# A two-layer hybrid decoder trunk on one core: token tile 0 taken through to the expert mixer ahead of tile 1

## The chip, the core and the metric

The kernel runs on one core of one Trainium2 chip. The metric is the device time of one execution in microseconds. Everything is float32 except a few masks.

## What is computed

Two layers (DEPTH = 2) over 256 tokens of width 1,024. Cut to what matters:

```python
cs = silu(c)
for l in range(2):
    sh1, sc1, g1, sh2, sc2, g2 = split(cs @ ada_w[l] + ada_b[l], 6)     # 1024 x 6144
    h = rmsnorm(x, norm1_g[l]) * (1 + sc1) + sh1
    p_conv, p_rwkv, p_q, p_kv, p_gate = split(h @ w_in[l])
    mix = concat(conv_mixer(p_conv), rwkv_mixer(p_rwkv), nsa_mixer(p_q, p_kv, p_gate))
    x = x + g1 * (mix @ w_out[l])
    h2 = rmsnorm(x, norm2_g[l]) * (1 + sc2) + sh2
    # PEER: 8 heads; each token picks 16 of 16,384 experts in each head
    q = h2 @ wq;  s1, s2 = q halves against 128 keys each
    top 16 of s1, top 16 of s2, top 16 of their 256 sums -> expert ids e, softmax weights gw
    act = gelu(sum(u[e] * h2)) * gw
    x = x + g2 * sum(act * v[e])
out = rmsnorm(x, final_g)
```

Each token needs 128 rows of u and 128 rows of v in each layer, 4 KB each: 537 MB are gathered in all.

## The kernel before, in words

The 256 tokens are T = 2 tiles of 128. The five engines each have a queue in program order, and meet through semaphores. A layer is one block. Its first part, the mixer, goes like this.

*Weights.* SyncE (SP) loads the matrices as chunks of 1,024 x 512 (2 MB, as two halves of 1 MB), in the order of CHUNKS, into two ring slots (w_in, compression, w_out, three of peer_wq), two "early" slots in scratch (six of the eight late ada_w chunks and the first of peer_wq) and a spare place. load_chunk (L376) waits until the chunk two places before has been used.

*Modulation.* For an ada_w chunk TensorE takes K_PE = 3 of the eight row blocks directly, against a broadcast of silu(c) (L1293), and VectorE sums the other five into one (reduce_chunk, L840 to L846), which TensorE adds (L1298) together with ada_b (L1303, four products by identity columns). For an early chunk VectorE sums all eight. The result stands as a [128, 512] broadcast, which ScalarE copies to `mod`. gain_and_scale (L824) and normed (L830, L833) then form h token by token, and transposes_h (L1281) turns it to channels.

*Mixer.* w_in products (L1323, L1333), the convolution on VectorE (L887), the low-rank products, the compression of keys and values (L1374), the bonus and token transposes (L1381, L1392), compressed scores (L1417), pairs (L1450) and their masks (L1001). Then comes the part that SCHEDULE orders for all four engines alike: the inversion of triangular blocks in six levels (level, join: L1461), the recurrence over four chunks of 64 tokens (solve, chunk, update), 16 attention units (attend(k), turn(k); units 0 to 7 are tile 0, 8 to 15 tile 1), the late modulations (mod) and the group norms (mean, variance, scaled). Then both tiles' output products (L1665), residual (L1154, L1155), norm and transposes.

*Experts.* For each head h queries (L1689) and key scores (L1697) are made for both tiles. choose(t, h) (L1164 to L1204) picks 16 experts of a head in a tile, on VectorE. 32 groups of 8 experts follow, 16 for each tile. GpSimd gathers 128 rows per expert with an indirect DMA (L507), u and v alternately, into rings of eight rows each. VectorE multiplies and sums a u row (L1223), ScalarE applies gelu and makes a diagonal matrix (L785), TensorE adds diag x v to two banks (L1716). A ring slot of u is free once VectorE has consumed it, one of v once TensorE has. GpSimd issues group 0's eight u rows, then u of group g and v of group g - 1 by turns. VectorE does choose(0, h + 1), experts(2h), choose(1, h), experts(2h + 1).

## Time and profile before

| | us |
|---|---|
| median of 3 runs | 2224.74 (2221.69 to 2228.7) |
| profiled execution | 2232.37 |
| its span | 2230.6 |
| PE busy (matmul) | 1727.7 (77%) |
| DVE busy | 1325.4 (59%) |
| ACT busy | 445.0 (20%) |
| POOL busy | 1171.4 (53%) |
| mean granted TensorE clock | 0.949 |
| HBM read | 644.59 MB, 289 GB/s over the span |

Times in a timeline count from the span's start. PE is TensorE's matmuls, PEld its weight loads, DVE VectorE, ACT ScalarE, POOL GpSimd. One float32 product is two MATMUL records. Layer 0 begins at about 7 us and layer 1 at about 1115 us.

### The profile page before, as it was taken

Reading aid. Unit: us, or ns where it says so; the run is one execution under the profiler, and the core shown is the slowest. Engines: PE = TensorE matmul, PEld = TensorE weight load, DVE = VectorE, ACT = ScalarE, POOL = GpSimd, SP = SyncE. Lnnn points to the kernel's source line nnn. Section 1 sums busy time; section 2 is a strip of 40 time slices with the busy share of each in tenths; the row PEclk is TensorE's granted clock in tenths of the full one; section 3 lists DMA queues with packets and bytes.
Section 4 is the critical chain, followed back from the end, with each engine's and each line's share of the span. In section 5 each row is a group of like instructions: output and inputs, shape, how many; then the busy total and the mean of one; then the engine's idle time right before and its main releaser. Section 6 shows DMA issues by size and latency. Waiting matters only on the chain. (4 is left out here: it accounts for less than half of the span.)

```text
span 2230.6 us, 20941 instructions
## 1 busy us (share of the span) xinstructions
PE 1727.7 (77%) x5841; PEld 917.8 (41%) x5841; DVE 1325.4 (59%) x3030; ACT 445.0 (20%) x1028; POOL 1171.4 (53%) x1196
## 2 busy tenths in 40 slices
PE   5999986788776677667779999868887666776776
PEld 3887654344322222222248876534433222222222
DVE  4945558788885444444359555577788754444443
ACT  1132231212122111111111332211222211111111
POOL 2000005777777777777520000067777777777774
PEclk9978998999999999999979799989999999999999
DMA  8650237999999999999887402479999999999997
GB/s 307 241 197 1 76 109 265 336 364 355 346 365 345 348 390 371 352 360 367 299 318 252 156 1 79 151 266 358 351 349 361 361 349 355 365 367 364 366 364 272
DMA packets 210027, 646.66 MB, mean 290 GB/s; under 512 B 19012, under 2 KB 30624, under 8 KB 209952
## 3 DMA queue, kind: packets, MB, share of 16 engines
q0 software_dynamic: 147456, 536.94, 65.1%
q1 hardware_dynamic: 62496, 108.78, 13.9%
q8 instruction: 40, 0.66, 0.1%
q14 instruction: 35, 0.29, 0.0%
HBM read 644.59 MB, written 1.05 MB: 289 GB/s over the span
## 5 line engine op out<-in xcount | busy, mean ns | idle before, releaser
L1716 PE MATMUL bank<-scratch,nsa 128*128 128x512 f32 x2048 | 1017.4, 627 | 409.9 <-DMA scratch<-in_peer_v_dram,idx_cur 349.9
L1223 DVE CUSTOM_DVE_ANT_0 scratch<-scratch,tok 128x1024 f32<-128x1024 f32 x512 | 616.4, 1224 | 501.1 <-DMA scratch<-in_peer_u_dram,idx_cur 497.3
L1716 PEld LDWEIGHTS bank<-scratch,nsa 128*128 128x128 f32 x2048 | 364.6, 195 | 1053.5 <-issue 506.6
L507 POOL DMA_INDIRECT scratch<-in_peer_v_dram,idx_cur x512 | 576.5, 1126 | 156.1 <-issue 135.1
L507 POOL DMA_INDIRECT scratch<-in_peer_u_dram,idx_cur x512 | 548.2, 1071 | 208.3 <-issue 116.0
L785 ACT ACTIVATE nsa<-ident,act_w 128x128 f32<-128x128 f32 x512 | 205.4, 401 | 1081.8 <-PE bank L1716 1054.5
L513 POOL COPY idx_cur<-idx_all 128x8 int32 (+1 forms) x64 | 20.3, 317 | 647.1 <-DVEq L1206 646.8
L1323 PE MATMUL bank<-hT,wring 128*128 128x256 f32 x640 | 144.1, 388 | 0.2 <-DMA wring<-in_w_in_dram 0.2
L1323 PEld LDWEIGHTS bank<-hT,wring 128*128 128x128 f32 x640 | 124.7, 195 | 18.9 <-issue 1.0
L1293 PE MATMUL bank<-wring,cT 128*128 128x512 f32 x72 | 40.5, 697 | 30.2 <-DMA wring<-in_ada_w_dram 30.2
L1665 PE MATMUL bank<-wring,mixT 128*128 128x512 f32 x128 | 56.3, 595 | 5.4 <-DVE mixT L1122 3.7
L1461 PE MATMUL bank<-scratch 128*128 128x128 f32 x448 | 57.3, 287 | 0.6 <-DVE scratch L1032 0.6
L1689 PE MATMUL bank<-hT,wring 128*128 128x256 f32 x256 | 56.6, 379 | 0.0
L1461 PEld LDWEIGHTS bank<-scratch 128*128 128x128 f32 x448 | 54.6, 201 | 2.4 <-issue 2.4
L1689 PEld LDWEIGHTS bank<-hT,wring 128*128 128x128 f32 x256 | 48.1, 191 | 6.2
L692 ACT ACTIVATE tok<-bank,stat 128x128 f32<-128x128 f32 (+1 forms) x64 | 26.4, 416 | 111.7 <-DVE stat L1082 111.7
L887 DVE SCALAR_TENSOR_TENSOR conv<-conv,cols_p 128x256 f32<-128x256 f32 x120 | 47.7, 478 | 0.0
L846 DVE SCALAR_TENSOR_TENSOR tok<-scratch,cT,tok 128x512 f32<-128x512 f32 x56 | 42.1, 752 | 2.0
L779 ACT ACTIVATE gel<-hid 128x8 f32<-128x8 f32 x64 | 13.4, 209 | 147.4 <-DVE hid L1223 147.3
L1223 DVE DVE_READ_ACCUMULATOR2_ANT hid<- 128x1 f32 x512 | 42.0, 82 | 0.0
L1570 PE MATMUL bank<-nsa 64*128 64x256 f32 (+1 forms) x128 | 39.9, 393 | 0.0
L1082 DVE TENSOR_REDUCE stat<-bank 128x2 f32<-128x256 f32 (+1 forms) x32 | 17.8, 557 | 36.7 <-PE bank L1572 36.4
(314 smaller groups left out, 1574.6 us busy)
## 6 DMA issues: line engine op xcount, KB each, us to landing
wring<-in_ada_w_dram SPq DMA_DIRECT2D x24, 1024.0 KB, 7.4
scratch<-in_ada_w_dram SPq DMA_DIRECT2D x24, 1024.0 KB, 10.6
wring<-in_w_in_dram SPq DMA_DIRECT2D x20, 1024.0 KB, 7.3
wring<-in_w_out_dram SPq DMA_DIRECT2D x8, 1024.0 KB, 6.2
wring<-in_peer_wq_dram SPq DMA_DIRECT2D x8, 1024.0 KB, 6.3
scratch<-in_peer_u_dram,idx_cur POOLq DMA_INDIRECT x512, 6.2
scratch<-in_peer_v_dram,idx_cur POOLq DMA_INDIRECT x512, 6.2
scratch<-in_peer_wq_dram SPq DMA_DIRECT2D x4, 1024.0 KB, 7.1
```

The costliest lines, as they stand in the source:

```text
L507: pool.indirect_dma_start(ring[:, k, :], None, table, bass.IndirectOffsetOnAxis(ap=at, axis=0)).then_inc(landed[k], 16)
L785: act.activation(diag[k % 2], ident[:, :], ACT.Copy, scale=act_w[:, b * GROUP + k:b * GROUP + k + 1])\
L846: ins = stt(out=total, in0=weights(i, k), scalar=cT[:, k:k + 1], in1=total, op0=ALU.mult, op1=ALU.add)
L887: ins = stt(out=cval[:, i, :], in0=win, scalar=col(row), in1=cval[:, i, :], op0=ALU.mult, op1=ALU.add)
L1223: dve.tensor_tensor_reduce(out=row, in0=row, in1=tok3[:, t, :], scale=1.0, scalar=0.0, op0=ALU.mult, op1=ALU.add, accum_out=hid[:, b * GRO ...
L1293: ins = mm(to[:, :], cT[:, k:k + 1].to_broadcast([P, P]), weights(i, k), start=(k == 0), stop=False)
L1323: ins = mm(bank[n % 4][:, i * SEQ:(i + 1) * SEQ], weights(ch, k)[:, cols], hT3[:, k, :], start=(k == 0), stop=(k == KC - 1))
L1461: ins = mm(bank[b + j][:, (u % 4) * P:(u % 4 + 1) * P], lhs[:, u, :], rhs[:, u, :] if rhs is not None else ident[:, :], start=True, stop=True)
L1570: mm(bank[k % 2][:, b * n:(b + 1) * n], qT[rows, h // 2, t * P:(t + 1) * P], keys[rows, h // 4, 0:n], start=True, stop=False, skip_group_c ...
L1665: ins = mm(bank[n - B_OUT][:, :], mix3[:, k, t * P:(t + 1) * P], weights(CH_OUT + i, k), start=(k == 4), stop=(k == 3))
L1689: ins = mm(bank[2 + h % 2][:, j * SEQ + t0:j * SEQ + t1], weights(CH_PEER + h // 2, k)[:, c0:c0 + P], hT3[:, k, t0:t1], start=(k == 0), st ...
L1716: ins = mm(bank[2 * t + c][:, :], diag[k % 2], v_ring[:, k, c * 512:(c + 1) * 512], start=False, stop=False, skip_group_check=True)
```

## The change

- Data layout: hT and mixT are stored tile by tile. norm 1 no longer waits for the modulation: x times 1/rms is transposed first, and scale and shift, held as columns in `affine`, are applied in the copies out of PSUM (h1_columns, h_columns). The shifts and scales are made with one-column products. norm2's h is also turned back to token rows for VectorE (transposes_back, tok_copies).
- Late ada_w chunks and the first of peer_wq go through one slot `side` of two halves, which GpSimd asks for (load_side). All eight row blocks of such a chunk are summed by VectorE. K_PE is 2.
- The convolution's group norm and some modulations stand within the w_in part. The pairs stand ahead of the compressed keys and scores.
- SCHEDULE goes on to the layer's end. Tile 0's recurrence output, group norm, output products, norm, queries and first choices stand ahead of most attention units of tile 1; group 0 of the experts stands ahead of tile 1's residual and norm. Queries and scores are made for one tile and head (a job) at a time, with one bank for the scores; a job's scores stand ahead of experts(g) on TensorE, its choice behind experts(g) on VectorE.
- GpSimd's gathers start after both recurrence outputs (y_psum), since their rings lie over the recurrence's tiles. The loops over tile 1's groups on the other engines are written out.

```diff
-CHUNKS = ([("ada_w", i, 1) for i in (2, 3, 0, 1)]
+CHUNKS = ([("ada_w", i, 1) for i in (2, 0, 3, 1)]
-          + [("ada_w", i, 1) for i in range(4, 12)]
+          + [("ada_w", i, 0) for i in range(4, 12)]
-EARLY = range(CH_MOD, CH_MOD + 6)
-EARLY_PLACES = [*EARLY, CH_PEER]
+SIDE_CHUNKS = [*range(CH_MOD, CH_MOD + 8), CH_PEER]
-K_PE = 3
+K_PE = 2
...
+                    def load_side(n):
+                        table, j, _ = CHUNKS[SIDE_CHUNKS[n]]
+                        for half in range(2):
+                            ks = slice(half * KC // 2, (half + 1) * KC // 2)
+                            if n:
+                                pool.wait_ge(side_used[half], n)
+                            of = a[table][L, :, j * 512:(j + 1) * 512].rearrange("l (k p) n -> p (l k) n", p=P)
+                            pool.dma_start(side4[:, ks, :], of[:, ks, :]).then_inc(side_landed[half], 16)
+
+                    load_side(0)
...
+                    for n in range(1, len(SIDE_CHUNKS)):
+                        load_side(n)
...
+                    pool.wait_ge(y_psum, T)
                     for g in range(2):
                         fetch_indices(g, g)
...
+                    def column_products(to, w, c, start, stop):
+                        for q in range(4):
+                            ins = mm(to[:, q:q + 1], w[:, q * P:(q + 1) * P], c, start=start, stop=stop,
+                                     skip_group_check=True)
+                        return ins
...
+                    def score(n):
+                        pe.wait_ge(q_ready, n + 1)
+                        if n == 0:
+                            pe.wait_ge(gn_inv, T + 1)
+                        else:
+                            pe.wait_ge(picked, n)
+                        for i in range(2):
+                            ins = mm(bank[6][:, i * P:(i + 1) * P], peer_q[n % 2][:, i, :], peer_kT[:, i, :],
+                                     start=True, stop=True)
+                        ins.then_inc(keys_scored, 1)
...
+            ("level", 5), ("turn", 8), ("join", 5), ("reduce", 6), ("attend", 9), ("solve", 0), ("turn", 9),
+            ("chunk", 0), ("mod", 6), ("update", 0), ("affine", 0), ("chunk", 1), ("update", 1), ("y", 0),
+            ("mean", 0), ("chunk", 2), ("variance", 0), ("update", 2), ("keys", 0), ("scaled", 0),
+            ("chunk", 3), ("reduce", 7), ("update", 3), ("out_nsa", 0), ("y", 1), ("out", 0), ("add", 0),
+            ("norm", 0), ("mod", 7), ("mean", 1), ("variance", 1), ("attend", 10), ("columns", 0), ("query", 0),
+            ("scaled", 1), ("turn", 10), ("score", 0), ("back", 0), ("choose", 0), ("attend", 11), ("turn", 11),
+            ("query", 1), ("attend", 12), ("turn", 12), ("score", 1), ("attend", 13), ("weights", 0),
+            ("choose", 1), ("turn", 13), ("attend", 14), ("turn", 14), ("attend", 15), ("turn", 15),
+            ("attend", 16), ("turn", 16), ("attend", 17), ("out_nsa", 1), ("out", 1), ("weights", 1),
+            ("experts", 0), ("add", 1), ("norm", 1), ("columns", 1)]
...
+CHOSEN_AT = sorted([(2 * h - 3, 0, h) for h in range(2, PEER_HEADS)] + [(2 * h + 4, 1, h) for h in range(PEER_HEADS)])
```

TensorE, from the end of the attention to the first expert groups. Before (L1665 output products, L1281 transposes of h2, L1689 queries, L1697 scores, L1716 expert rows):

```order
L1589 MATMUL bank<-tok,nsa 64x128 x4
L1665 MATMUL bank<-wring,mixT 128x512 x24
L1281 MATMUL bank<-ident,tok 128x128 x8
L1673 MATMUL bank<-ident,conv 128x128 x2
L1665 MATMUL bank<-wring,mixT 128x512 x8
L1689 MATMUL bank<-hT,scratch 128x128 x16
L1281 MATMUL bank<-ident,tok 128x128 x8
L1697 MATMUL bank<-conv,nsa 128x128 x2
```

The changed kernel at the end of the attention (L1749 output products, here tile 1's; L1804 expert rows; L1368 transposes of h2; L1775 queries; L1786 scores; L1377 transposes back):

```order
L1704 MATMUL bank<-hT,nsa 64x128 x4
L1749 MATMUL bank<-wring,mixT 128x512 x16
L1798 MATMUL bank<-zero_b 128x512 x2
L1804 MATMUL bank<-scratch,nsa 128x512 x16
L1368 MATMUL bank<-ident,tok 128x128 x8
L1775 MATMUL bank<-hT,wring 128x128 x16
L1786 MATMUL bank<-conv,side_total 128x128 x2
L1804 MATMUL bank<-scratch,nsa 128x512 x16
L1377 MATMUL bank<-ident,hT 128x128 x8
```

Tile 0's output products, transposes, first query and scores are gone from here, to a place before attention unit 11; tile 1's transposes (L1368) now stand behind the sixteen products of group 0.

VectorE in the changed kernel, behind the eight rows of group 0 (L1294 weights of the group; L1216, L1217 residual; L850 to L867 norm; L883 columns of h2; L1286 the first row of group 1; in the kernel before, the same residual steps stood ahead of the first choice):

```order
L1294 TENSOR_TENSOR nsa<-nsa,wexp 128x8
L1216 TENSOR_TENSOR work<-bank,gates_b 128x512
L1217 TENSOR_TENSOR x_sb<-x_sb,work 128x512
L1216 TENSOR_TENSOR work<-bank,gates_b 128x512
L1217 TENSOR_TENSOR x_sb<-x_sb,work 128x512
L850 TENSOR_SCALAR stat<-stat 128x1
L851 RECIPROCAL stat<-stat 128x1
L867 TENSOR_SCALAR tok<-x_sb,stat 128x512
L883 TENSOR_SCALAR hT<-bank,affine 128x128 x4
L1286 ISA scratch,nsa<-scratch,tok 128x1024
```

Tile 1's residual, norm and columns moved from before the first choice to between the groups 0 and 1.

## Rows read from the trace of the kernel before

**Rows 1.** The page, DMA queues: packets, MB, share of 16 engines.
```profile
q0 software_dynamic: 147456, 536.94, 65.1%
```

**Rows 2.** Busy time by stretch: stretch and its length, busy by engine, PEclk, DMA share, GB/s.
```profile
49.50:134.70 85.20, 81.99 (x399) 71.66 (x398) 69.44 (x133) 20.96 (x42) 0.00 (x0) 0.98 0.77 268
134.70:184.20 49.50, 45.67 (x250) 39.18 (x251) 21.04 (x46) 8.51 (x18) 0.00 (x0) 0.66 0.22 81
184.20:246.20 62.00, 61.42 (x422) 49.66 (x423) 37.14 (x85) 20.89 (x67) 0.00 (x0) 0.97 0.00 1
246.20:297.60 51.40, 46.86 (x307) 30.99 (x306) 26.95 (x57) 16.74 (x34) 0.00 (x0) 0.93 0.35 123
297.60:346.00 48.40, 43.32 (x176) 26.50 (x177) 27.09 (x60) 7.34 (x14) 0.00 (x0) 1.00 0.38 134
...
361.00:1110.00 749.00, 543.68 (x1233) 217.26 (x1234) 445.32 (x1062) 134.12 (x317) 564.66 (x534) 0.97 0.95 353
```

**Rows 3.** Timeline of POOL: start, us, engine, line, op, [idle before it <- its releaser].
```profile
347.30 1.12 POOL L507 DMA_INDIRECT scratch<-in_peer_u_dram,idx_cur  x1 [1.06 <-issue]
...
362.96 1.16 POOL L507 DMA_INDIRECT scratch<-in_peer_u_dram,idx_cur  x1 [5.60 <-DVE hid L1223]
...
366.69 1.99 POOL L507 DMA_INDIRECT scratch<-in_peer_u_dram,idx_cur  x1 [0.30 <-issue]
...
389.86 0.96 POOL L507 DMA_INDIRECT scratch<-in_peer_u_dram,idx_cur  x1 [0.97 <-POOL idx_cur L513]
...
1100.19 0.94 POOL L507 DMA_INDIRECT scratch<-in_peer_v_dram,idx_cur  x1 [0.31 <-issue]
...
1495.85 0.96 POOL L507 DMA_INDIRECT scratch<-in_peer_u_dram,idx_cur  x1 [0.97 <-POOL idx_cur L513]
```

**Rows 4.** Timeline of PE in layer 0, the same columns.
```profile
49.48 57.50 PE L1323 MATMUL bank<-hT,wring 128*128 128x256 f32 x256
...
134.73 13.13 PE L1374 MATMUL bank<-mixT,wring 128*128 128x45 f32 x64 [3.24 <-DMA wring<-in_nsa_cv_w_dram]
147.66 2.04 PE L1381 MATMUL bank<-work,heads 128*128 128x512 f32 x2
...
184.23 2.02 PE L1461 MATMUL bank<-ident,scratch 128*128 128x128 f32 x16 [1.74 <-DVE scratch L1010]
...
246.25 1.90 PE L1489 MATMUL bank<-scratch 128*128 128x64 f32 x16
...
303.17 17.43 PE L1665 MATMUL bank<-wring,mixT 128*128 128x512 f32 x40 [1.83 <-DVE mixT L1122]
...
402.28 10.79 PE L1716 MATMUL bank<-scratch,nsa 128*128 128x512 f32 x24
```

**Rows 5.** Timeline of DVE: the first choice and the first expert row.
```profile
336.27 0.29 DVE L1164 MAX8 work<-bank 128x8 f32<-128x128 f32 x1
...
345.58 0.23 DVE L1204 TENSOR_SCALAR idx_all<-work,layer_base 128x16 int32<-128x16 f32 x1
...
360.91 1.23 DVE L1223 CUSTOM_DVE_ANT_0 scratch<-scratch,tok 128x1024 f32<-128x1024 f32 x1 [0.20 <-DVE idx_all L1204]
```

**Rows 6.** Groups of instructions: shapes and count | busy us, mean ns | idle before.
```profile
L846 DVE SCALAR_TENSOR_TENSOR tok<-scratch,cT,tok 128x512 f32<-128x512 f32 x56 | 42.1, 752 | 2.0
L1303 PE MATMUL bank<-brow,ident 128*128 128x128 f32 x192 | 28.1, 295 | 0.0
```

**Rows 7.** Busy time by stretch: fourteen groups with choices, fourteen without.
```profile
414.56:744.74 330.18, 250.76 (x612) 109.04 (x610) 244.03 (x677) 68.61 (x150) 252.51 (x238) 0.97 0.96 353
744.74:1066.87 322.13, 223.48 (x453) 77.64 (x454) 143.18 (x243) 48.27 (x127) 244.40 (x240) 0.99 0.98 366
```

**Rows 8.** Waits of DVE from 414 to 745 us: us in total, times, longest.
```profile
DVE work L1164 <- PE bank L1697: 10.2, 5, 2.1
```

**Rows 9.** The page, DMA issues: KB each, median us from issue to landing.
```profile
scratch<-in_ada_w_dram SPq DMA_DIRECT2D x24, 1024.0 KB, 10.6
```

More of the change, by code:

```diff
@@ L1815 @@
[L1815 to L1821 removed]
+MOD_BANK = [7, 5, 5, 3, 2, 3, 6, 7]
```

1148 lines of the change are left out of this document (621 added, 527 removed).

## The prediction

> **What bounds the kernel now.** I read the page's DMA lines first, then busy time by stretch, then the timelines of GpSimd, TensorE and VectorE around the start of the gathers. A layer has two halves. In the second, the software queue that carries the expert rows fills 65.1% of the 16 DMA engines' span [rows 1], and in the gather stretch of layer 0 the DMA share is 0.95 at 353 GB/s [rows 2]: that half is bound by transfers, and no engine change shortens it much. In the first half (mixer, about 346 us) the DMA share falls to 0.00 to 0.38 between 184 and 346 us while PE is busy for 61.4 of 62.0, 46.9 of 51.4 and 43.3 of 48.4 us [rows 2]: a chain over TensorE and VectorE. So only two things count: when the gathers reach their steady pace, and how long they then last.
>
> As the point where the steady pace begins I take the first gather of group 2, for it needs group 1's first row consumed. It is at 389.86 us in layer 0 and at 1495.85 in layer 1 [rows 3]. The last gather of layer 0 is issued at 1100.19 [rows 3], so what follows that point is 710 us. The first gather at 347.30 is not such a point: after eight rows GpSimd sits idle for 5.60 us until VectorE has consumed one [rows 3]. Gathers may start early and gain nothing if the consumer is late. The question for this change is whether that happens.
>
> **The change part by part**, in layer 0's times. Times of the changed kernel are estimates from the rows named.
>
> Start to first w_in product (now 49.48 [rows 4]). The transposes now come ahead of the modulation, and scale and shift go into the PSUM copies, so the two 1.2 us passes over 1,024 columns per tile leave the chain; gains no longer are 0.5 MB broadcasts. Against it, K_PE goes from 3 to 2, one more VectorE step of 0.75 us [rows 6] per chunk, and the 2 MB of GpSimd's first side chunk join the loads. I take -2 us, ends -6 and +6 (the side chunk's 2 MB at the 268 GB/s of the next stretch are 7.8 us).
>
> w_in to the end of the compression (now 49.48 to 147.66 [rows 4]). TensorE runs through. Added to its queue: modulations 0 and 1, each about 1 us of sum product plus 1.17 us of bias products (28.1 us over 24 [rows 6]), the two group-norm products of the convolution (about 1 us each), and modulation 2 as four one-column products. Their price no row shows. The nearest is the compression, 64 records in 13.13 us, 0.2 us each, two records to a float32 product [rows 4]; so 8 records, 1.6 us; bounds 0.4 (the columns alone) and 2.4. Together +8. Removed: the 3.24 us for which the compression waited for its weights [rows 4], for TensorE now arrives later than they do. Net +4.
>
> Compression's end to level 0 of the inversion (now 147.66 to 184.23, 36.6 us at a granted clock of 0.66 over the stretch around it [rows 2, 4]). Out: four early modulations (11 us) and a wait. In: modulations 3, 4 and 5 at 1.6 us, a wait of about 2 us for bonus (ScalarE turns to the compression's sigmoid only after four token copies), and a new wait: after the pair masks VectorE reduces chunk 5, a first step of about 0.5 and seven of 0.75, 5.8 us [rows 6], and TensorE's modulation 5, the compressed keys and the scores stand behind it. The pairs do go ahead of the compression, but the scores follow them and level 0 follows the scores. I get 33.5 us, -3.
>
> Levels (184.23 to 246.25 [rows 4]). Two attention units and two modulations fewer stand in it, but a level's period is set by the chain product, copy, product, add, and a unit mostly fills its gaps. I take 57.5 us: -4.5, ends 0 and -11. Sum so far: -5.5, the solve at 240.7.
>
> Solve to the end of the first choice. Now 246.25 to 345.81, 99.6 us: the recurrence with six units and four modulations (51.4 us [rows 2]), output products for three of four halves (17.43 us for 40 records, 0.436 each [rows 4]), norm, query, choice (336.27 to 345.81, 9.5 us [rows 5]). After: recurrence about 24 us with reductions 6 and 7 inside, output products of tile 0 alone 14 us (32 records), add and norm 5 us, group norm of tile 1, unit 10, columns and query 17 us, the scaled norm of tile 1 (with its square root's table) 5 us, choice 9.5 us. Sum 76.5 us; the choice ends at 317.2, **28.6 us earlier**, and the first gather follows it.
>
> First choice to group 2. Now 44.1 us (345.81 to 389.86). After: VectorE must do units 10 to 15's rest (7 steps at about 3 to 4 us) and choice 1 (9.5 us) before group 0, some 30.5 us, so its first expert row is consumed at 347.7 (now 360.91 [rows 5]). TensorE must do the same units and tile 1's output products (14 us) before group 0's expert rows: these end 48.7 us after the choice, at 366. Then eight rows at 10.79/6 = 1.80 us [rows 4], 14.4 us, if they have landed. Only then come tile 1's squares, root, scaling, transposes and columns (5.3 us, with a table load), because group 0 stands ahead of norm 1 on TensorE and ScalarE, and VectorE stands at columns 1 ahead of group 1. Group 2's first gather is at 366 + 14.4 + 5.3 + 1.2 = 387.
>
> Of the 28.6 us only **2.9** are left. The remaining 6 MB of peer_wq are asked for once tile 1's output is done, about 360 us; at 353 GB/s they take 18 us, but the DMA engines would be idle then anyway: behind the 16 gathers nothing else may be issued until 387. Their cover is that wait; without it they would cost the 18 us.
>
> The gathers. Fourteen groups with choices take 330.2 us, the next fourteen 322.1 [rows 7]: 8 us more. In the first set VectorE waits 10.2 us for scores at L1164 [rows 8]. With the scores one group ahead that wait goes. What is late next is the DMA (share 0.96 there [rows 7]), so the gain lies between 0 and 8; I take 3, since most of VectorE's freed time turns into waiting for rows. Bytes and issue slots per group stay the same.
>
> Sum: 2.9 + 3 = 6 us a layer, 12 us in all. The profiled execution took 2232.4 us (span 2230.6), 7.6 above the median of 2224.7; taken off the median, **2213 us**.
>
> **The rivals.**
>
> (a) The early start is kept in part. If tile 1's output and norm are done before group 0's rows have landed, group 1 follows as soon as its rows are there, and what counts is the first consumed row: 347.7 against 360.9, 13 us a layer, 26 in all: 2198 us. For it: TensorE is not the only limit in that stretch. Against: the queue order, which is certain.
>
> (b) Nothing: start and middle cancel, the gathers are unchanged; 2224 us. For it: DMA share 0.95, and a net front of 3 us is the difference of sums over 340 us. That the moves do less than they say (the side chunk and reduction 5 delay level 0) belongs here.
>
> (c) **Slower: late side chunks.** All eight late ada_w chunks now share one buffer of two halves, so a half is asked for only when the reduction before has left it. Now an early chunk's megabyte lands after 10.6 us in the median, with a buffer of its own [rows 9]. The reductions 1, 2, 3, 4 come about 10 to 13 us apart from the release of the second half to its next use; from about 10 us per half on, each microsecond more is paid three or four times, by VectorE and by TensorE behind it. And GpSimd's own issue varies: 1.99 us for a gather while VectorE runs expert rows back to back, 0.94 otherwise [rows 3]. At 16 us a half the stalls are 3 + 6 + 6 = 15 us a layer; less the 6 gained, 9 a layer: 2243 us. It decides from 12 us a half on.
>
> GpSimd's issue time about doubles under VectorE's back-to-back rows [rows 3], which speaks for (c). The Trainium skill ("SBUF — State Buffer", section "SBUF: two separate sides") states the mechanism: a DMA issued from GpSimd needs descriptors written over a port shared with VectorE, which certain VectorE instructions lock, and it advises to issue from the ACT or SP queue. By that rule moving 18 loads a layer from SP to GpSimd loses, and the way is (c), 2243 us. No row shows such a plain load from GpSimd. "DMA: Bandwidth & Descriptors" (section on the anatomy of one DMA) gives 2.0 us + bytes/436e3 for one from that queue, an estimate of 4.4 us per megabyte when alone, by which (c) would not occur.
>
> **How the numbers follow.** Forecast 0.40 (2202 to 2222), (a) 0.20, (b) 0.17, (c) 0.23. The range goes from 2186, taking in (a) with a better stretch of levels, to 2247 for (c). A measurement of this kernel tells about 0.3%, 7 us, from no change. Faster by more: three quarters of the forecast, (a), a little of (b): 0.53. Slower: (c) and a little of (b): 0.25. Within: 0.22.
>
> **What would show it.** First gather near 318 us; first expert row on VectorE near 348; then GpSimd idle for some 20 us after eight gathers, and once more before 387; group 2's first gather near 387. No wait of VectorE at choices in the gather stretch, and fourteen groups in 327 us. (c) shows as VectorE waiting for side<-in_ada_w, (a) as group 2 before 380. I am wrong if the first choice is not at least 15 us earlier, or if group 0 is not what holds norm 1.

## The result and the profile after

The changed kernel takes **2332.86 us** (median of 4 runs, 2331.21 to 2360.95) beside 2226.72 for the kernel before: 1.0481 times, 95% interval 1.0394 to 1.0568, slower. The forecast was 2213 with a range of 2186 to 2247. The profiled execution is the longest of its runs, 2360.95 us with a span of 2359.2; a second profile of the same kernel, taken with the experiments, has 2325.76 us and a span of 2324.0, near the median. Both are used below.

Marks on GpSimd show where the time went: the copy of a group's indices, and a layer's last gather. Times in layer 1 count from the last gather of layer 0.

| | before | first profile | second profile |
|---|---|---|---|
| layer 0: to group 5's copy | 461.5 | 483.9 | 481.1 |
| group 5's to group 19's | 329.3 | 356.3 | 350.3 |
| group 19's to the last gather | 309.4 | 326.6 | 310.1 |
| layer 1: to group 5's copy | 466.4 | 495.7 | 493.8 |
| group 5's to group 19's | 331.4 | 349.1 | 350.6 |
| group 19's to the last gather | 307.7 | 322.8 | 312.7 |

In the second profile the parts add up to 92.9 us of the 93.4 by which the span grew: **47.0** up to group 5 (19.6 and 27.4), **40.2** in the fourteen groups that hold most of the choices (21.0 and 19.2), 5.7 behind them. In the first the span grew by 128.6; 27 of the 36 us more lie behind group 19's copy, in the groups without choices, where the same engines do the same work (see the last section). The stretch from group 5 to group 19 holds ten choices before the change and eleven after it, of some 9.5 us of VectorE each [rows 5].

The page of the first profile, busy time of the engines and the queue of the gathers, which had 65.1% [rows 1] and now carries GpSimd's 36 side loads too (37.75 MB):

```profile
PE 1760.1 (75%) x6365; PEld 997.3 (42%) x6365; DVE 1338.2 (57%) x3144; ACT 489.8 (21%) x1116; POOL 1258.8 (53%) x1232
...
q0 software_dynamic: 157248, 574.69, 67.7%
```

TensorE and VectorE do little more than before (PE 1727.7, DVE 1325.4); ScalarE is busy for 45 us more, 33 of them in table loads for the exponentials and gelu (62 in place of 36). Most of the time is lost in waits. GpSimd's timeline, answering [rows 3]:

```profile
337.08 1.02 POOL L508 DMA_INDIRECT scratch<-in_peer_u_dram,nsa  x1 [1.00 <-POOL nsa L514]
...
370.07 1.16 POOL L508 DMA_INDIRECT scratch<-in_peer_u_dram,nsa  x1 [23.01 <-DVE nsa L1286]
371.53 1.97 POOL L508 DMA_INDIRECT scratch<-in_peer_v_dram,nsa  x1 [0.30 <-issue]
...
392.09 0.94 POOL L508 DMA_INDIRECT scratch<-in_peer_v_dram,nsa  x1 [0.30 <-issue]
393.04 0.20 POOL L514 COPY nsa<-idx_all 128x8 int32 x1
413.49 1.16 POOL L508 DMA_INDIRECT scratch<-in_peer_u_dram,nsa  x1 [20.26 <-DVE nsa L1286]
```

The two idle stretches of some 20 us are there as forecast, but the first gather is at 337.1 (forecast 318, before 347.3), VectorE's first expert row at 368.0 (forecast 348), and group 2's first gather at 413.5 (forecast 387, before 389.9). The first choice is out 10.2 us earlier than before in layer 0 and some 5 in layer 1, less than the 15 us under which the prediction called itself wrong. TensorE's timeline of layer 0, answering [rows 4], shows where the front fell behind:

```profile
144.84 13.89 PE L1493 MATMUL bank<-scratch,wring 128*128 128x45 f32 x64 [6.22 <-DMA wring<-in_nsa_cv_w_dram]
...
193.56 3.78 PE L1580 MATMUL bank<-ident,scratch 128*128 128x128 f32 x16
...
251.33 2.00 PE L1608 MATMUL bank<-scratch 128*128 128x64 f32 x16
...
259.76 3.67 PE L1622 MATMUL bank<-scratch 128*128 128x64 f32 x16 [5.36 <-ACT scratch L755]
...
373.71 14.00 PE L1749 MATMUL bank<-wring,mixT 128*128 128x512 f32 x32 [0.69 <-ACT mixT L739]
387.55 0.60 PE L1798 MATMUL bank<-zero_b 128*128 128x512 bf16 x2
387.98 8.74 PE L1804 MATMUL bank<-scratch,nsa 128*128 128x512 f32 x20
...
405.24 3.75 PE L1804 MATMUL bank<-scratch,nsa 128*128 128x512 f32 x4 [1.59 <-DMA scratch<-in_peer_v_dram,nsa]
408.79 1.35 PE L1368 MATMUL bank<-ident,tok 128*128 128x128 f32 x8
```

The compression still waits for its weights (6.22 us, where 3.24 stood before) and ends at 158.7, 9 later than forecast. From there to level 0 it is 34.8 us (forecast 33.5), the levels take 57.8 (57.5). Then TensorE waits 5.36 us in the solve. Group 0's v rows take 21.0 us, and tile 1's transposes come right behind them.

The granted clock of TensorE is lower than before: 0.917 in the mean of this profile, 0.949 before. Two stretches of the first profile, columns as in rows 2, the compression and the way from the solve to the first choice:

```profile
144.84:158.73 13.89, 13.89 (x65) 13.89 (x66) 5.56 (x9) 0.00 (x0) 1.50 (x2) 0.50 0.71 257
251.33:335.90 84.57, 55.76 (x317) 38.76 (x316) 41.86 (x108) 18.54 (x37) 3.01 (x5) 0.85 0.15 50
```

The compression runs wholly at the lower level (0.50, that is 1.2 GHz), behind 6.22 us in which TensorE was idle. In the second stretch TensorE is busy for 55.8 of 84.6 us at 0.85, where the kernel before had 0.93 and 1.00 [rows 2].

The groups with choices are read from all three engines, here group 7 in the first profile. TensorE, ScalarE, VectorE:

```profile
492.38 0.61 PE L1786 MATMUL bank<-conv,side_total 128*128 128x128 f32 x4
492.82 3.74 PE L1775 MATMUL bank<-hT,wring 128*128 128x128 f32 x32
499.30 7.13 PE L1804 MATMUL bank<-scratch,nsa 128*128 128x512 f32 x16 [2.74 <-ACT nsa L788]
```

```profile
489.21 0.22 ACT L776 ACTIVATE wexp<-wexp 128x16 f32<-128x16 f32 x1
496.60 0.38 ACT L770 ACTIVATE side_total<-bank 128x256 f32<-128x256 f32 x1 [7.17 <-PE bank L1775]
497.00 1.28 ACT L782 ACT_TABLE_LOAD   x1
498.29 0.21 ACT L782 ACTIVATE nsa<-nsa 128x8 f32<-128x8 f32 x1
```

```profile
498.64 0.17 DVE L1294 TENSOR_TENSOR nsa<-nsa,wexp 128x8 f32<-128x8 f32 x1 [6.16 <-ACT nsa L782]
```

VectorE has consumed its u rows at 492.5. It then stands 6.16 us for gelu (L782), because ScalarE stands 7.17 us for a query (L770), which TensorE makes only behind the v rows of the group before. The page of the first profile, waits over the span (us, times, longest):

```profile
ACT side_total L770 <- PE bank L1775: 218.6, 32, 11.9
DVE nsa L1294 <- ACT nsa L782: 183.7, 64, 11.4
```

Before the change that wait of VectorE was 28.2 us in all.

### The profile page after: what moved, and what is told of

It reads as the page before. It is cut to its first block and busy times, and to the rows that moved or that the text cites. A ratio compares the mean times of both kernels' runs of the same rounds, so it can differ in the third digit from the quotient of the medians.

```text
span 2359.2 us, 21595 instructions
## 1 busy us (share of the span) xinstructions
PE 1760.1 (75%) x6365; PEld 997.3 (42%) x6365; DVE 1338.2 (57%) x3144; ACT 489.8 (21%) x1116; POOL 1258.8 (53%) x1232
## 5 line engine op out<-in xcount | busy, mean ns | idle before, releaser
L1804 PE MATMUL bank<-scratch,nsa 128*128 128x512 f32 x2048 | 1026.3, 636 | 422.7 <-DMA scratch<-in_peer_v_dram,nsa 321.1
L1286 DVE CUSTOM_DVE_ANT_0 scratch<-scratch,tok 128x1024 f32<-128x1024 f32 x512 | 609.0, 1224 | 398.4 <-DMA scratch<-in_peer_u_dram,nsa 393.8
L1804 PEld LDWEIGHTS bank<-scratch,nsa 128*128 128x128 f32 x2048 | 373.9, 198 | 1047.5 <-issue 620.9
L508 POOL DMA_INDIRECT scratch<-in_peer_u_dram,nsa x512 | 584.2, 1141 | 296.0 <-issue 119.7
L508 POOL DMA_INDIRECT scratch<-in_peer_v_dram,nsa x512 | 596.6, 1165 | 156.0 <-issue 146.5
L788 ACT ACTIVATE nsa<-ident,nsa 128x128 f32<-128x128 f32 x512 | 202.2, 401 | 927.6 <-PE bank L1804 905.4
L457 POOL DMA_DIRECT2D side<-in_ada_w_dram x32 | 24.4, 764 | 444.1 <-DVEq L912 409.0
L1429 PE MATMUL bank<-hT,wring 128*128 128x256 f32 x640 | 144.1, 387 | 0.0
L1429 PEld LDWEIGHTS bank<-hT,wring 128*128 128x128 f32 x640 | 124.4, 195 | 19.3 <-issue 1.9
L1294 DVE TENSOR_TENSOR nsa<-nsa,wexp 128x8 f32<-128x8 f32 x64 | 10.8, 168 | 183.7 <-ACT nsa L782 183.7
L907 DVE SCALAR_TENSOR_TENSOR side_total<-side,stat,side_total 128x512 f32<-128x512 f32 x112 | 84.2, 752 | 5.8
L514 POOL COPY nsa<-idx_all 128x8 int32 (+1 forms) x64 | 20.7, 323 | 90.9 <-issue 90.7
L1775 PE MATMUL bank<-hT,wring 128*128 128x128 f32 x512 | 59.9, 275 | 0.0
L1775 PEld LDWEIGHTS bank<-hT,wring 128*128 128x128 f32 x512 | 58.8, 193 | 1.0 <-issue 1.0
L1749 PE MATMUL bank<-wring,mixT 128*128 128x512 f32 x128 | 57.2, 605 | 1.4 <-ACT mixT L739 1.4
L770 ACT ACTIVATE side_total<-bank 128x256 f32<-128x256 f32 x32 | 12.3, 384 | 218.6 <-PE bank L1775 218.6
L1383 PE MATMUL bank<-stat,wring 128*128 128x1 f32 x192 | 43.0, 353 | 5.8 <-DVE wring L907 5.8
L1383 PEld LDWEIGHTS bank<-stat,wring 128*128 128x128 f32 x192 | 42.1, 330 | 6.5 <-DVE wring L907 6.5
## 6 DMA issues: line engine op xcount, KB each, us to landing
wring<-in_peer_wq_dram SPq DMA_DIRECT2D x8, 1024.0 KB, 19.3
```

Source lines behind the costliest of these rows:

```text
L508: pool.indirect_dma_start(ring[:, k, :], None, table, bass.IndirectOffsetOnAxis(ap=at, axis=0)).then_inc(landed[k], 16)
L788: act.activation(diag[k % 2], ident[:, :], ACT.Copy, scale=act_w[:, b * GROUP + k:b * GROUP + k + 1])\
L907: ins = stt(out=total, in0=weights(i, k), scalar=cT[:, k:k + 1], in1=total, op0=ALU.mult, op1=ALU.add)
L1286: dve.tensor_tensor_reduce(out=row, in0=row, in1=tok3[:, t, :], scale=1.0, scalar=0.0, op0=ALU.mult, op1=ALU.add, accum_out=hid[:, b * GRO ...
L1383: ins = mm(to[:, q:q + 1], w[:, q * P:(q + 1) * P], c, start=start, stop=stop, skip_group_check=True)
L1429: ins = mm(by_tile(bank[n % 4], i), weights(ch, k)[:, cols], hT4[:, :, k, :], start=(k == 0), stop=(k == KC - 1))
```

## The experiments

All ratios are to the kernel before, with 95% intervals. As the two profiles of the change differ by 31 us in the gather stretch alone, the single moves are read from stretches of their profiles; their ratios overlap with each other and with the change's. Each move has one profile, and the same stretch of fourteen groups differs by up to 6 us between the two profiles of the change.

**The change once more.** 

> The changed kernel as it is, once more: it gives the spread of the gather stretch from one execution to the next on this chip, beside which the others are read. The first profile took 343.6 and 339.0 us for the fourteen groups without choices, the eight experiments between 320.6 and 341.2, with nothing changed there. Expected: time 2315 to 2340, front as in the first profile (group 2's first gather at 413 in layer 0), the groups with choices 343 to 352, those without 325 to 344. If the front moved by more than 2 us the readings of single moves above would be in doubt.

2322.24 us, 1.0434 (1.0358 to 1.0510). Group 2's first gather is at 410.6, 2.9 earlier than in the first profile, a little more than the 2 us allowed; the wait before it depends on v rows landing. Fronts are compared to about 3 us below. Fourteen groups with choices took 350.3 and 350.6, close to each other; the rest lay within the other executions.

### Is the transfer itself slower?

In the first profile both halves of the gather stretch were slower by 21 us [rows 7], which looked like one uniform cause. Two were tried.

```diff
 rings_aligned (of the change)
-        bias_c = sb("bias_c", 48)
-        affine = sb("affine", 32)
         tok = sb("tok", T * D)
...
         scratch = sb("scratch", 16384)
+        bias_c = sb("bias_c", 48)
+        affine = sb("affine", 32)
```

> The changed kernel with bias_c and affine allocated behind scratch, so that the expert rings begin at byte 110720 of each partition as before the change (a multiple of 128), not at 111040 (a multiple of 64 only). Nothing else moves. Question: why do fourteen groups take 351.4 and 343.6 us where they took 330.2 and 322.1. Theory A (the place of the rings makes the packets of the gathers longer): both sets come back to about 330 and 323, mean packet of 4 KB from 181 to about 175 ns, the time falls by 60 to 80 us against the profiled 2361 (45 to 80 against the median of 2333). Rival B (the written-out loops or the order of the engines' work): both sets stay within 3 us, the time stays at 2327 to 2361. The front (group 2's first gather at 413.5) stays in either case.

2326.34 us, 1.0430 (1.0363 to 1.0497). The two sets of fourteen groups, from group 3's copy to group 17's and from there to group 31's as in the expectation, took 344.1 and 320.6 us in layer 0 and 346.4 and 331.0 in layer 1. Theory A asked for 330 in the first of each pair: refuted.

```diff
 before_shifted (of the kernel before; five small tiles, 320 bytes)
+        cT = sb("cT", KC)
+        idx_cur = sb("idx_cur", NIDX * GROUP, I32)
+        hid = sb("hid", 2 * GROUP)
+        gel = sb("gel", 2 * GROUP)
+        act_w = sb("act_w", 2 * GROUP)
         tok = sb("tok", T * D)
...
```

> The kernel before with 80 floats of small tiles (cT, idx_cur, hid, gel, act_w) allocated ahead of tok, so that the rings move by 320 bytes to 111040. Theory A: fourteen groups go from 330 and 322 to about 345 to 351 and 338 to 343, the time rises by 60 to 80 us to 2285 to 2305. Rival B: no change, 2220 to 2235.

2236.73 us, 1.0053 (1.0007 to 1.0099): 0.5%, far from the 60 to 80 us of theory A.

```diff
 before_unrolled (of the kernel before; the same in VectorE's and TensorE's loop)
-                    with act.Fori(TG // 2, NG // 2) as i:
+                    for i in range(TG // 2, NG // 2):
```

> The kernel before with the loops over tile 1's groups written out on TensorE, ScalarE and VectorE, as the change has them. Theory A: no change (2220 to 2235; fourteen pure groups 322). Rival B, that the code of written-out loops must be fetched beside the gathers and engines stall for it: groups 16 to 31 go from 23.0 to 24.5 us each, +20 to +24 us a layer, 2265 to 2275; the first fourteen groups stay at 330.

2232.96 us, 1.0016 (0.9976 to 1.0056): written-out loops cost nothing that can be measured. In the half without choices most of the first profile's loss is not in the second (in layer 0 327.7 us where the first has 343.6), so most of it is chance. The other half needs a cause of its own.

### ScalarE's order in the groups with choices

```diff
 copies_behind (ScalarE alone, of the change)
+                    order = list(SCHEDULE)
+                    for at in range(SCHEDULE.index(("experts", 2)), len(order) - 1):
+                        if order[at][0] == "experts":
+                            lo = at
+                            while order[lo - 1][0] in ("query", "score"):
+                                lo -= 1
+                            order[lo:at + 1] = [order[at]] + order[lo:at]
-                    for part, i in SCHEDULE:
+                    for part, i in order:
```

> The changed kernel with ScalarE's query copy put behind the diagonals of experts(g), for g from 2 on, where it stands ahead of gelu(g) now; TensorE, VectorE and GpSimd as they are. Theory A: in the groups with choices gelu waits behind the query copy, that for TensorE's query products, and these for the v rows of the group before; VectorE, which has about 10.2 us of choice and 9.2 us of rows in a group, stands 5.4 us for gelu, so its round is 24.8 us, over the 23.5 of the transfers. With the copy behind, the wait at L1294 falls from 79 us in fourteen groups to under 20, the first fourteen groups fall from 344 to 355 us to about 330, and the time by 30 to 45 us to about 2295. Rival B: TensorE is late with the v rows anyway (its queries are split in two and weight loads doubled: 270 busy us in place of 251), then ScalarE's order changes nothing and the first set stays over 343, the time over 2320.

2313.89 us, 1.0375 (1.0297 to 1.0452). The fourteen groups from the fifth to the nineteenth copy, where the second profile of the change has 350.3 and 350.6 us, took 339.3 and 342.0. Waits in that stretch of layer 0, first of the change (second profile), then here:

```profile
ACT side_total L770 <- PE bank L1775: 79.7, 11, 10.0
DVE nsa L1294 <- ACT nsa L782: 67.9, 14, 10.5
```

```profile
DVE scratch L1293 <- DMA scratch<-in_peer_u_dram,nsa: 56.4, 39, 3.0
DVE conv L1228 <- PE bank L1793: 17.8, 10, 4.1
...
DVE nsa L1301 <- ACT nsa L782: 7.9, 14, 1.0
```

The wait for gelu falls from 67.9 to 7.9 us. Of the 60 us the groups get 11: the rest turns into waiting for rows (19.1 to 56.4) and for scores (17.8). So the order of one copy explains about half of the 20 us a layer, and theory A, which asked for about 330 us, holds only in part.

### What holds the front

```diff
 group0_behind (rows: VectorE's u rows and gelu; sums: ScalarE's diagonals and TensorE's v rows)
-            ("experts", 0), ("add", 1), ("norm", 1), ("columns", 1)]
+            ("rows", 0), ("add", 1), ("norm", 1), ("columns", 1), ("sums", 0)]
```

> The changed kernel with the expert rows of group 0 on TensorE and their diagonals on ScalarE put behind tile 1's norm and columns; VectorE's u rows, their gelu and everything else stay in place. If group 0 on TensorE is what holds norm 1 (it stands there from 388.0 to 409.0), the transposes of tile 1 come at about 393, group 1's rows at about 396 and group 2's first gather at about 398 in place of 413.5: 12 to 16 us a layer, 24 to 32 in all, about 2305 beside 2333. Rival: the v rows are the limit, which are issued between 371 and 393 by turns with group 1's u rows; then TensorE's rows of group 0 and 1 end no earlier, GpSimd waits for v slots in place of u slots, and less than 10 us of the time is gained in all.

2311.86 us, 1.0338 (1.0274 to 1.0402). TensorE's timeline:

```profile
376.48 14.00 PE L1757 MATMUL bank<-wring,mixT 128*128 128x512 f32 x32 [0.69 <-ACT mixT L739]
395.21 1.97 PE L1376 MATMUL bank<-ident,tok 128*128 128x128 f32 x8 [4.73 <-DVE tok L875]
...
398.26 14.12 PE L1812 MATMUL bank<-scratch,nsa 128*128 128x512 f32 x32 [0.24 <-ACT nsa L791]
```

The transposes come at 395.2 in place of 408.8 and group 2's first gather at 400.5, so group 0 did hold norm 1. But group 5's copy is only 4.7 us earlier in layer 0 (476.4) and 10.6 in layer 1 (483.2): the 14 us of sums are still to be done, now behind the norm.

```diff
 reduce_behind
-            ("level", 5), ("turn", 8), ("join", 5), ("reduce", 6), ("attend", 9), ("solve", 0), ("turn", 9),
+            ("level", 5), ("turn", 8), ("join", 5), ("attend", 9), ("solve", 0), ("reduce", 6), ("turn", 9),
 side_held
                     for n in range(1, len(SIDE_CHUNKS)):
+                        if n == 4:
+                            chunk_wait(pool, CH_CMP)
                         load_side(n)
```

> The changed kernel with the reduction of late chunk 6 on VectorE put behind attend(9) and solve. Theory: TensorE waits 5.36 us at 254.4 for ScalarE's copy of MV, which stands behind the exponentials of unit 9, which wait for its maximum, which VectorE makes only after the 6.1 us of the reduction. With it behind, that wait goes below 1.5 us, the solve to the first choice shortens by 4 to 5 us, and all of the layer behind it comes 4 to 5 us earlier: 8 to 10 us in all, about 2323. Rival: the modulation 6 then waits for the reduction on TensorE, and the wait only moves: less than 2 us a layer.

2321.73 us, 1.0409 (1.0317 to 1.0500). The chain that it cuts is in the change's rows of VectorE and ScalarE:

```profile
250.05 5.58 DVE L907 SCALAR_TENSOR_TENSOR side_total<-side,stat,side_total 128x512 f32<-128x512 f32 x7
...
257.00 0.68 DVE L1206 TENSOR_REDUCE stat<-bank 128x2 f32<-128x512 f32 x1
```

```profile
257.71 0.47 ACT L731 ACTIVATE tok<-bank,stat 128x256 f32<-128x256 f32 x1 [10.66 <-DVE stat L1206]
...
259.11 0.60 ACT L755 ACTIVATE scratch<-bank 128x512 f32<-128x512 f32 x1
```

With the reduction behind, the solve's third product stands 3.0 us after its first (251.69 and 254.70) where it stood 8.4 (251.33 and 259.76), and the first choice is out 2.9 us earlier in layer 0 (332.9; the change 335.8) and 1.8 in layer 1: some of the 5.4 us is lost again before the choice, and 2 to 3 a layer are left there. Group 5's copy is 3.3 us earlier in layer 0 and 3.9 later in layer 1, so that they last is not shown.

> The changed kernel with GpSimd's fifth side chunk (asked for at 131.3 and 134.6 us, while the compression's weights are on their way) held back until these have landed. Theory: the side chunk shares the DMA engines with the compression's weights, whose second half lands after 15.1 us in place of 10.3; held back, the wait of the compression falls from 6.22 to about 1.5 us and everything behind it is 4 to 5 us earlier, 8 to 10 us in all, about 2323. Rival: the held chunk is late for its reduction and modulation (TensorE waits for it after the compression or at the pairs), and nothing or less than 3 us a layer is left.

2314.42 us, 1.0386 (1.0304 to 1.0468). SyncE and GpSimd in the first profile of the change, then the compression on TensorE with the chunk held:

```profile
129.31 0.37 SPq L399 DMA_DIRECT2D wring<-in_nsa_ck_w_dram  x1
129.72 1.72 SPq L399 DMA_DIRECT2D wring<-in_nsa_cv_w_dram  x1
```

```profile
131.34 0.75 POOL L457 DMA_DIRECT2D side<-in_ada_w_dram  x1 [8.97 <-DVEq L912]
134.60 0.75 POOL L457 DMA_DIRECT2D side<-in_ada_w_dram  x1 [2.51 <-DVEq L917]
```

```profile
139.59 9.67 PE L1495 MATMUL bank<-scratch,wring 128*128 128x45 f32 x64 [0.34 <-DMA wring<-in_nsa_cv_w_dram]
```

The second half of the weights lands after 9.2 us in place of 15.1, the wait falls to 0.34, the compression starts 5.3 us earlier, and it also takes less, 9.67 us in place of 13.89, at a granted clock of 0.74 in place of 0.50:

```profile
139.59:149.26 9.67, 9.67 (x65) 9.67 (x66) 4.33 (x3) 3.49 (x5) 1.49 (x2) 0.74 0.92 333
```

With the wait gone the compression ends 9.5 us earlier, more than the wait was long. Level 0 comes only 6.3 us earlier (187.28), the first choice 5.7 us (layer 0) and 7.5 us (layer 1) earlier than in the second profile, and group 5's copy 3.1 and 5.3. The wait went as the theory said; what reaches the gathers is about what it asked for.

> The changed kernel with all four moves: group 0's sums behind tile 1's norm, query copies behind the diagonals, reduction 6 behind the solve, the fifth side chunk held. If the four causes are separate and add: 21 + 38 + 9 + 9 = 77 us below 2333, 2256. The kernel before is at 2227, so the change would still be slower by 1.3%. If one cause hides another the sum is less, 2270 to 2290. A value under 2240 would mean that the parts help each other.

**2279.60 us**, 1.0223 (1.0151 to 1.0294), which no longer overlaps with the change's 1.0434 (from 1.0358): 43 us below the change's 2322, and 53 below its 2333, where 77 were expected. Group 5's copy is at 467.7 and 480.0 (the change 481.1 and 493.8, before 461.5 and 466.4), the choices take 340.2 and 343.7.

That is less than 77 not because the causes hide each other, but because three of the four gains in that sum were expected ones, and two of them came out smaller. From the profiles, up to group 19's copy and for both layers together, against the second profile of the change: group 0's sums behind the norm 13.8 us, the copies behind 12.9, the reduction behind 4.4, the side chunk held 12.8. These add up to 43.9, and the four moves together give 44.2. Of the 87.2 us that the change lost up to there, 43.0 stay: 19.8 in the two fronts and 23.2 in the groups.

The fronts show what the change does. With the four moves the first choice is out 20.0 us (layer 0) and 14.3 us (layer 1) earlier than in the kernel before, but from there to group 5's copy it takes 26.2 and 27.9 us longer.

### What is left

```diff
 four_moves_thin (SyncE, beside the four moves)
+                            if i > CH_PEER:
+                                to, of = to[:, :, 0:64], of[:, :, 0:64]
                             sp.dma_start(to, of).then_inc(landed, 16)
```

> The four moves, and of the last three chunks of peer_wq only columns 0 to 63 of 512 are loaded, so 0.75 MB in place of 6 MB a layer; the queries use what else lies in the slots, so other experts are chosen. Theory: these 6 MB are asked for at 374 to 397 us, beside the gathers of groups 1 to 3, where they had idle DMA engines before the change (320 to 347 us); at 350 GB/s they cost 15 to 17 us a layer. Without them the first fourteen groups fall from 347 and 352 to about 335 to 338, the time from 2280 to about 2250. Rival: what makes the first set long is TensorE (900 matmuls in place of 612 there) and its score wait; then the time falls by less than 10.

2269.90 us, 1.0209 (1.0139 to 1.0280) beside 1.0223: nothing measurable. Group 5's copy is at 466.8 and 477.7, the choices take 337.7 and 338.0 us, 2.5 and 5.6 less. (The 347 and 352 of the expectation are from group 3's copy to group 17's; there it is 344.7 and 346.0.) Up to group 19's copy that is 11.3 us for both layers; the expected 15 to 17 us a layer are refuted. A megabyte of these loads lands after 19.3 us in the change where it took 6.3, which suggests that it is the loads that wait for the gathers more than the reverse.

```diff
 rows_early (beside copies_behind, reduce_behind and side_held)
-            ("choose", 1), ("turn", 13), ("attend", 14), ("turn", 14), ("attend", 15), ("turn", 15),
+            ("rows", 0), ("choose", 1), ("turn", 13), ("attend", 14), ("turn", 14), ("attend", 15), ("turn", 15),
-            ("attend", 16), ("turn", 16), ("attend", 17), ("out_nsa", 1), ("out", 1), ("weights", 1),
-            ("experts", 0), ("add", 1), ("norm", 1), ("columns", 1)]
+            ("attend", 16), ("turn", 16), ("attend", 17), ("sums", 0), ("rows", 1), ("out_nsa", 1), ("out", 1),
+            ("weights", 1), ("add", 1), ("norm", 1), ("columns", 1)]
```

> Three of the four moves (query copies behind, reduction 6 behind, fifth side chunk held), and in place of the fourth: VectorE takes group 0's u rows ahead of choice 1 and group 1's ahead of tile 1's residual, TensorE takes group 0's v rows ahead of tile 1's output products. Groups 0 and 1 belong to tile 0, so nothing of tile 1 need precede them. Theory: the idle time of the gathers after the first eight (23 us) falls to about 8, group 2's first gather comes at 370 to 376 us in place of 388, 10 us or more a layer earlier, about 2258. Rival: tile 1's output products end 14 us later on TensorE, with them the peer_wq loads and norm 1, and the gathers wait for v slots in groups 2 and 3 instead; then the time stays at 2275 to 2285.

2292.89 us, 1.0302 (1.0224 to 1.0381): not better than four_moves. GpSimd's timeline:

```profile
342.32 1.16 POOL L510 DMA_INDIRECT scratch<-in_peer_u_dram,nsa  x1 [5.01 <-DVE nsa L1303]
369.59 1.16 POOL L510 DMA_INDIRECT scratch<-in_peer_u_dram,nsa  x1 [5.13 <-DVE nsa L1303]
380.84 0.94 POOL L510 DMA_INDIRECT scratch<-in_peer_v_dram,nsa  x1 [10.09 <-PE bank L1821]
...
429.54 1.16 POOL L510 DMA_INDIRECT scratch<-in_peer_u_dram,nsa  x1 [30.16 <-DVE nsa L1303]
```

Group 2's first gather is at 369.6, 20 us ahead of the kernel before, and yet group 5's copy is at 477.5, 16 behind it. The idle time came back as 10.09 and 30.16 us; tile 1's output products (391.9 to 405.8 on TensorE) and norm (transposes at 410.5) are still ahead of group 2's rows. The rival was right in kind: the gathers wait for v slots in group 2, and the time lies even above its 2275 to 2285. An early first gather of group 2 says nothing as long as tile 1's work lies in front of the engines.

```diff
 scores_two_ahead (beside the four moves; score_bank is 3 for odd jobs from 3 on, else 6)
-        SCHEDULE += jobs_at("score", _g) + jobs_at("query", _g + 1)
+    SCHEDULE += jobs_at("score", _g + 1) + jobs_at("query", _g + 2)
```

> The four moves, and the key scores of a job made one more group ahead (behind the v rows of group g-2 on TensorE, not of g-1), by turns in two banks; its query one more group ahead too. Theory: in the change the scores stand ahead of experts(g), but behind the v rows of group g-1, which land as late as VectorE's u rows of g; so VectorE waits for them at each choice (17 to 20 us in fourteen groups with the four moves), more than the 10.2 us before the change. With two groups the wait falls under 3 us, and the fourteen groups from the fifth to the nineteenth copy of the indices, 340 and 344 us with the four moves and 329 to 332 before the change, fall to 330 to 334: the time from 2280 to about 2262. Rival: the doubled weight loads of the queries, which are made for one tile at a time, and the two table loads a group of ScalarE are what is left; then these groups stay over 337 and the time over 2270.

2281.78 us, 1.0259 (1.0185 to 1.0333). VectorE's wait at the choice is gone from the waits of that stretch (14.7 us with four_moves), and the time did not move: the groups took 336.5 and 337.8 (3.7 and 5.9 less), group 5's copy came 5.1 and 4.3 later. Up to group 19's copy the two kernels differ by 0.2 us: what the groups gained, the front lost. The score wait was real and worth next to nothing.

> The five moves together with bias_c and affine behind scratch, so the best version of the change that the experiments point to. The place of the rings gave 1.0430 beside 1.0481 and 1.0434 for the change, and in the kernel before 1.0053 with them shifted: worth 0 to 12 us. Expected 2250 to 2265, so still slower than the kernel before (2227) by 1 to 1.7%. A time within 5 us of the other kernel of this call means that the place of the rings is worth nothing that can be measured.

2290.30 us, 1.0317 (1.0238 to 1.0396), not below scores_two_ahead: the rings' place is worth nothing here, and **no version beats the kernel before**.

```diff
 short_queries (of scores_two_ahead; with stop at the same block)
-                            for k in range(KC):
+                            for k in range(KC if n < 2 else 1):
 no_exp_tables (of scores_two_ahead)
-                        act.activation(wexp[:, cols], wexp[:, cols], ACT.Exp).then_inc(wexp_exp, 1)
+                        act.activation(wexp[:, cols], wexp[:, cols], ACT.Copy).then_inc(wexp_exp, 1)
```

> scores_two_ahead with the queries of jobs 2 to 15 made from one of the eight row blocks only (the rest of the product is left out, so other experts are chosen). It takes 3.3 us of TensorE's 3.7 us per query away, and the doubled weight loads with it. If TensorE's queries are what keeps the fourteen groups from the fifth to the nineteenth copy at 336.5 and 337.8 us beside 329 to 332 before the change, they fall to 330 or below and the time to about 2268. If they stay within 2 us, TensorE is not their cause.

2275.30 us, 1.0179 (1.0099 to 1.0258). The groups took 340.7 and 339.2, not less: TensorE's queries are not what is left there. Group 5's copy did come 6.8 and 10.0 us earlier (465.9 and 474.3), which suggests that the front does pay for them.

> scores_two_ahead with the exponential of the experts' weights left out (a copy in its place), so ScalarE loads no table for it and none back for gelu: 2.6 us less of ScalarE in each group with a choice. If ScalarE's table loads are the cause of what is left, the fourteen groups fall from 336.5 and 337.8 to about 330 and the time to about 2268; if not, they stay within 2 us.

2295.51 us, 1.0264 (1.0192 to 1.0336). 347.2 and 343.6, even 10.7 and 5.8 more than with the tables, which nothing here explains: not ScalarE's tables either. **Open**: in scores_two_ahead, with every wait that was found in them gone, these fourteen groups still take about 7 us a layer more than before, hardly more than the 6 us between two profiles of one kernel. That they lie in the transfers is only argued by exclusion. The larger part is the front, 11.3 and 17.8 us a layer; that it is tile 1's work behind the first choice is what group0_behind, rows_early and short_queries point to, and no run removes it.

## Why the prediction was wrong

It forecast 12 us gained and the change lost 106. Point by point, in its own steps, for layer 0 in the first profile:

- **Start to the first product** (-2): 50.8 us where 49.5 was [rows 4], +1.3, within its ends. The column products cost 0.22 us a record (3.55 us for 16), close to the 0.2 taken from the compression.
- **To the compression's end** (+4, 149.7): 158.7. TensorE reaches the compression 7.1 us later than before, 5.8 of them behind the first product, where 8 were forecast. But the step "Removed: the 3.24 us for which the compression waited for its weights [rows 4], for TensorE now arrives later than they do" failed: the wait is 6.22. The weights are asked for when TensorE leaves their slot, so they move with it; and the side chunk, asked for 2 us later, shared the DMA engines with them. side_held shows the second part: 6.22 to 0.34 us, and with it the compression takes 4.2 us less.
- **To level 0, levels** (-3, -4.5): 34.8 and 57.8 beside 33.5 and 57.5. Right within 1.3 us.
- **Solve to the first choice** (76.5): 84.6 us from the solve to the copy of group 0's indices, 8.1 more. The terms that the step lists add up to 74.5, not 76.5, so the estimates were short by 10. The step left out that reduction 6 stands ahead of unit 9's maximum, and behind that ScalarE's copies for the solve. reduce_behind shows 5.4 us of wait there, of which 2 to 3 come back at the choice. The rest is open. It was priced at the pace of the kernel before, whose stretch has a granted clock of 0.93 to 1.00 [rows 2], and ran at 0.85; what that costs no run separates.
- **First choice to group 2** (70): 77.6, where the kernel before takes 43.8. The mechanism, group 0 holding norm 1, was right (group0_behind). Mis-sized were the eight v rows, 14.4 taken and 21.0 measured; TensorE waits for the last ones to land (2.12 and 1.59 us), which are issued by turns with group 1's u rows. The errors of the steps so far are 3.3 (+1.3 in place of -2), 5.8, 1.3, 0.3, 8.1 and 7.8 us; together they are the 26.5 us between 387 and 413.5. For the change itself the yardstick held: group 2 is 23.6 us late and group 5 22.4. For its variants it did not: group 2's first gather is no start of a steady pace. group0_behind moved it by 10 us and group 5 by 4.7; rows_early moved it 20 us ahead of the kernel before and lost 16 by group 5. What counts is when TensorE and VectorE have tile 1's output and norm and the first sums behind them, and the change moves that work behind the first choice: in the second profile the choice comes 10.3 us earlier (layer 1: 3.9) and the way to group 5's copy is 29.9 us longer (31.2).
- **Layer 1** has no sum of its own; the forecast doubled layer 0. Its front lost 27.3 us in the second profile where layer 0's lost 19.6. Of the 7.7 us more, 4.5 are there when the compression ends: 15.7 us later than before the change, counted from the last gather of layer 0, where it is 11.2 in layer 0.
- **The gathers** (-3): +20 a layer from group 5 to group 19, the worst single term. It costed a wait that goes (L1164 [rows 8]) and "what is late next is the DMA". It never read ScalarE's queue, where the query copy now stands ahead of gelu. copies_behind shows 9 to 11 us a layer of it. The removed wait did not go either: the one score bank is filled behind the v rows of the group before, 17.8 us once gelu no longer hides it.
- **Rival (c)**, slower by late side chunks (0.23), had the right sign and the wrong place. The side chunks land after 5.7 us in the median, and VectorE stands only 5.8 us in all ahead of the steps that sum them; their price is paid by the compression's weights. The page's DMA and reduction rows of the first profile:

```profile
side<-in_ada_w_dram POOLq DMA_DIRECT2D x32, 1024.0 KB, 5.7
...
L907 DVE SCALAR_TENSOR_TENSOR side_total<-side,stat,side_total 128x512 f32<-128x512 f32 x112 | 84.2, 752 | 5.8
```

Each of GpSimd's issues took 0.75 us, the one at 131.34 too, which falls into a reduction of VectorE (128.67 to 134.25). So moving plain loads to GpSimd did not by itself lose, as the prediction took from the rule that it quoted. That rule, in the Trainium skill ("SBUF — State Buffer", "SBUF: two separate sides"), names VectorE instructions in a 2-port perf mode; that these reductions are of that kind no run shows, so the trace is no test of it. The estimate of 4.4 us per megabyte, from the Trainium skill ("DMA: Bandwidth & Descriptors", "Anatomy of one DMA — SWDGE (gpsimd) path"), lies below the measured 5.4 us at least and 5.7 in the median.

Of the two causes that carry most, ScalarE's order was in no case of the forecast; tile 1's work behind the first choice was in its sum, at 26 us a layer where 34 were measured. Both were to be read from the order of the queues.

## What to carry to other kernels

When work is put ahead of other work, walk every engine's queue at the new place, and ask of each instruction that waits what stands behind it; an engine that is 20% busy can still set the pace. Starting a stage early is worth nothing while the work that it overtook must be done before the stage can run on: measure from a mark several rounds in, not from its first step. A load that is released by an engine moves with that engine, so its wait does not vanish because the engine is late; and here the work behind the wait ran at a lower clock as well.

## What the runs showed of the hardware

The gather stretch differs between executions of the same instructions far more than the rest. The groups from the nineteenth copy on, in layer 0, first profile and second profile of the same kernel (the stretch, its length, then busy times; the last three numbers are the clock, the DMA share and GB/s):

```profile
840.21:1133.78 293.57, 193.79 (x390) 67.41 (x389) 129.63 (x242) 43.85 (x111) 227.06 (x205) 0.98 0.95 344
```

```profile
831.39:1108.83 277.44, 195.27 (x391) 68.98 (x389) 128.06 (x241) 43.85 (x111) 210.89 (x204) 0.97 0.97 361
```

Over all profiles this stretch took 271.8 to 293.6 us with the change's order and 274.5 to 290.1 with the order before. The kernel before has 276.1 us in layer 0, so most of the 17.5 us that the first profile shows here is no effect of the change. One profile cannot tell a difference of 20 us in such a stretch.

Two things had little or no effect: a gather's target that starts at a multiple of 64 and not of 128 bytes (1.0053, 1.0007 to 1.0099, in the kernel before; 1.0430 and 1.0434 with and without the alignment in the changed one), and 16 groups of written-out code in place of a loop (1.0016, 0.9976 to 1.0056).

The compression's 64 records took 13.89 us at a granted clock of 0.50 and 9.67 us at 0.74.
